# Moving the norms of a gated unit among its u and v products

**Profile.** One profiled execution on the slowest core, in us unless ns is written; L12 is line 12 of the kernel. 1 busy time (PEld: TensorE's weight loads), 2 busy tenths in 40 slices (PEclk: granted clock), 3 DMA queues, 4 the chain that ended last, 5 costly groups with the idle time before them and its releaser, 6 DMA issues.

```text
span 3984.4 us, 56611 instructions; the slowest of 8 cores (3954.1 to 3984.4 us)
## 1 busy us (share of the span) xinstructions
PE 3775.4 (95%) x18402; PEld 1742.8 (44%) x18402; DVE 1587.2 (40%) x2439; ACT 1445.7 (36%) x1880; POOL 465.6 (12%) x453
## 2 busy tenths in 40 slices
PE   6598999999999999999999999989999999999998
PEld 2344444444444444444444444444444444444443
DVE  3463433323323366542122235556666221221655
ACT  0265677777777777711111100012222111111000
POOL 2000000000000022210000012234443000000111
PEclk9799999999999999999999999999999999999999
DMA  7654345353452478753333268853335333222664
GB/s 127 141 125 107 97 113 131 100 127 99 108 131 84 132 210 228 200 130 80 72 85 82 71 141 226 227 131 92 100 103 126 89 78 73 69 54 85 201 191 134
DMA packets 411305, 488.02 MB, mean 122 GB/s; under 512 B 128434, under 2 KB 278770, under 8 KB 409076
## 3 DMA queue, kind: packets, MB, share of 16 engines
q1 hardware_dynamic: 386332, 418.08, 37.5%
q0 software_dynamic: 24688, 66.32, 10.4%
HBM read 377.17 MB, written 148.64 MB: 132 GB/s over the span
## 4 chain that ended last, share of the span: by engine, by line
PE 79%; DVE 7%; DMA 4%; issue 4%; SPq 2%; POOL 2%; ACT 2%; DVEq 0%; POOLq 0%; ACTq 0%
PE bpair L205 79%; POOL arena L673 2%; DVE arena L667 1%; DVE arena L698 1%; DVE arena L670 1%; SPq L457 1%; ACT arena L1134 1%; DMA arena<-KT_s 1%; SPq L471 1%; DVE arena L715 1%; DMA arena<-mixT_s 1%; DMA arena<-w_in 1%; DMA V_s<-arena 1%; DVE arena L853 0%; DMA arena<-xTown 0%
## 5 line engine op out<-in xcount | busy, mean ns | idle before, releaser
L205 PE MATMUL bpair<-arena 128*128 128x512 bf16 (+4 forms) x18402 | 3775.4, 367 | 194.7 <-DMA arena<-KT_s 35.5
L205 PEld LDWEIGHTS bpair<-arena 128*128 128x128 bf16 (+2 forms) x18402 | 1742.8, 98 | 2226.8 <-issue 300.2
L900 ACT ACTIVATE arena<-bpair 128x1024 bf16<-128x1024 f32 (+3 forms) x1152 | 1047.2, 952 | 452.8 <-PE bpair L205 447.2
L972 DVE TENSOR_TENSOR arena<-bpair,arena 128x512 bf16<-128x512 f32 x352 | 243.1, 691 | 936.6 <-PE bpair L205 935.8
L971 ACT ACTIVATE arena<-bpair 128x512 bf16<-128x512 f32 x352 | 210.2, 597 | 1021.5 <-PE bpair L205 997.9
L673 POOL TENSOR_TENSOR arena<-arena 128x1 f32<-128x1 f32 x160 | 198.2, 1239 | 1183.2 <-DVE arena L672 1183.2
L698 DVE SCALAR_TENSOR_TENSOR arena<-arena,bpair 128x512 f32<-128x512 f32 x256 | 174.7, 685 | 364.7 <-PE bpair L205 358.9
L853 DVE RECIPROCAL arena<-arena 64x128 f32<-64x128 f32 x256 | 221.2, 911 | 5.8
L715 DVE SCALAR_TENSOR_TENSOR arena<-arena 128x1024 f32<-128x1024 f32 x128 | 164.4, 1284 | 69.9 <-POOL arena L673 69.7
L711 DVE SCALAR_TENSOR_TENSOR arena<-arena 128x1024 f32<-128x1024 f32 x128 | 163.2, 1275 | 0.2 <-issue 0.2
L667 DVE BATCH_NORM_STATS2 arena<-arena 128x6 f32<-128x512 f32 x160 | 110.8, 692 | 87.1 <-ACT arena L1134 77.7
(11 more groups left out here) (60 smaller groups left out, 495.1 us busy)
## 6 DMA issues: line engine op xcount, KB each, us to landing
arena<-V_s SPq DMA_DIRECT2D x288, 256.0 KB, 4.4
x_s<-arena SPq DMA_DIRECT2D x96, 512.0 KB, 3.1
arena<-x_s SPq DMA_DIRECT2D x96, 512.0 KB, 4.5
aT_s<-arena SPq DMA_DIRECT2D x172, 256.0 KB, 2.5
arena<-KT_s SPq DMA_DIRECT2D x288, 140.0 KB
arena<-aT_s SPq DMA_DIRECT2D x32, 1152.0 KB, 7.8
arena<-ffn_w POOLq DMA_DIRECT2D x44, 512.0 KB, 5.9
V_s<-arena SPq DMA_DIRECT2D x32, 512.0 KB, 7.4
```

The lines of the kernel that those rows point to most:

```text
L205: return lambda e: e.matmul(out, lhsT=lhsT, rhs=rhs, start=start, stop=stop, skip_group_check=True)
L900: S.add('act', lambda e: e.activation(out=pT[idx % 3].b3(2, 512)[:, :, c0:512], in_=bp[:, :].rearrange("p (u t) -> p u t", u=2)[:, :, c0:5 ...
L972: S.add('dve', lambda e: e.tensor_tensor(out=at.b[:, hf * 512:(hf + 1) * 512], in0=bu, in1=sgt.b, op=ALU.mult), reads=[buk, sgt.k()], writ ...
```

**Starting point.**

- median of 3 runs: 3991.19 us (3981.15 to 4063.51)
- profiled execution: 3986.0 us
- its span, slowest core: 3984.4 us (cores 3954.1 to 3984.4)
- PE busy: 3775.4 us, 95%
- DVE busy: 1587.2 us, 40%
- ACT busy: 1445.7 us, 36%
- POOL busy: 465.6 us, 12%
- mean granted clock of TensorE, slowest core: 0.981

**Task.**

```python
def layer_norm(x, g, b):
    mu = jnp.mean(x, axis=-1, keepdims=True)
    var = jnp.mean(jnp.square(x - mu), axis=-1, keepdims=True)
    return (x - mu) * lax.rsqrt(var + LN_EPS) * g + b

def gmlp_mixer(x, w_in, v_ln_g, v_ln_b, w_s, b_s, w_out):
    uv = jax.nn.gelu(x @ w_in, approximate=False)      # x: (4, 8192, 1024), w_in: (1024, 2048)
    u, v = jnp.split(uv, 2, axis=-1)
    v = layer_norm(v, v_ln_g, v_ln_b)
    vb = v.reshape(bsz, nc, 128, 8, 128)               # blocks of 128 positions, 8 groups
    w = jnp.where(mask[None], w_s, 0)                  # chunk-causal mask
    s = jnp.einsum('gij,bcjgd->bcigd', w, vb) + b_s.T[None, None, :, :, None]
    return (u * s.reshape(bsz, s_len, 1024)) @ w_out

x = layer_norm(ALPHA * x + gmlp_mixer(...), mix_ln_g[1], mix_ln_b[1])
x = layer_norm(ALPHA * x + swiglu(...), ffn_ln_g[1], ffn_ln_b[1])
```

**Patch.** Four blocks' residuals are loaded ahead instead of two. The norm of an output block is cut into two: `fin_a` (statistics and gain) and `fin_b` (bias, cast, store, next load, transpose). They are no longer queued in `g_out`, but one block later in order: blocks 0 and 1 of a tile among the u products that follow its `g_out`, blocks 2 and 3 among the next v products. The last six norms go into `g_out(7)` and the start of the next feed-forward. The norm of v is cut too: a block's statistics are queued behind the Gelu of the next block, and its Identity and gain behind them, the last block's inside the `g_out` that follows. In tile 0 four u groups come ahead of the v products and four behind them, with the constants between. Three of the eight loads of `Wuv` are issued four blocks later in the preceding stage.

```diff
--- before.py
+++ after.py
@@ -1078,7 +1078,7 @@
         a_load(F0, 1, 1)
 
         def hook_c1(g):
-            if g >= 2 and late:
+            if g >= 6 and late:
                 late.pop(0)()
             if g == 16:
                 ld(gbv.k(), gbv.f, vln_g[0:1, :].broadcast_to([128, D]), 'gbv')
@@ -1118,13 +1118,43 @@
                       reads=[src.k(x) for x in ks], writes=[tl.k(r)], dkey=('row', i))
 
         ln3 = LNOut(F0['Z'], F0['xb'] + xb3, gb1, x2_s, 'x2', x3_s, 'x3', X3, 3)
-        ln3.load()
-        ln3.load()
+        for _ in range(4):
+            ln3.load()
         u3 = uT.f3(8, 512)
         g3 = gst.b3(8, 512)
 
+        held3 = []
+
+        def fin_a(g):
+
+            p = ln3.pieces(g)
+            for fn in p[:3]:
+                fn()
+            held3.append(p[3])
+
+        def fin_b():
+            held3.pop(0)()
+            ln3.store()
+            ln3.load()
+            if len(ln3.pend) > 1:
+                ln3.transpose()
+
+        def v_norm_a(b):
+            v = vs[b % 3]
+            return (b, v, stats(v.f, v.k()))
+
+        def v_norm_b(b, v, sc):
+            mv, rs, nbt = sc['mv'], sc['rs'], sc['nb']
+            S.add('dve', lambda e: e.tensor_scalar(out=nbt.f[:, 0:1], in0=mv.f[:, 0:1], scalar1=-1.0, scalar2=rs.f[:, 0:1], op0=ALU.mult, op1=ALU.mult),
+                  reads=[mv.k(), rs.k()], writes=[nbt.k()])
+            S.add('act', lambda e: e.activation(out=v.f, in_=v.f, func=AF.Identity, bias=nbt.f[:, 0:1], scale=rs.f[:, 0:1]),
+                  reads=[v.k(), rs.k(), nbt.k()], writes=[v.k()])
+            S.add('pool', lambda e: e.tensor_tensor(out=vln[b].b, in0=v.f, in1=gbv.f, op=ALU.mult), reads=[v.k(), gbv.k()], writes=[vln[b].k()])
+
         def g_v(t):
+
             x3 = X2[t].b3(8, 512)
+            g0 = 4 * (t - 2)
             for b in range(4):
                 v = vs[b % 3]
                 for hf in range(2):
@@ -1134,25 +1164,30 @@
                     S.add('act', lambda e, bk=bk, hf=hf, v=v: e.activation(out=v.f[:, hf * 512:(hf + 1) * 512], in_=bk, func=AF.Gelu), reads=[bkk], writes=[v.k()])
                 if ln2.pend and b == 2:
                     ln2.transpose()
-                sc = stats(v.f, v.k())
-                mv, rs, nbt = sc['mv'], sc['rs'], sc['nb']
-                S.add('dve', lambda e, mv=mv, rs=rs, nbt=nbt: e.tensor_scalar(out=nbt.f[:, 0:1], in0=mv.f[:, 0:1], scalar1=-1.0, scalar2=rs.f[:, 0:1], op0=ALU.mult, op1=ALU.mult),
-                      reads=[mv.k(), rs.k()], writes=[nbt.k()])
-                S.add('act', lambda e, v=v, rs=rs, nbt=nbt: e.activation(out=v.f, in_=v.f, func=AF.Identity, bias=nbt.f[:, 0:1], scale=rs.f[:, 0:1]),
-                      reads=[v.k(), rs.k(), nbt.k()], writes=[v.k()])
-                S.add('pool', lambda e, v=v, b=b: e.tensor_tensor(out=vln[b].b, in0=v.f, in1=gbv.f, op=ALU.mult), reads=[v.k(), gbv.k()], writes=[vln[b].k()])
-
-        def g_u(t):
+                if b == 0 and t >= 2:
+                    fin_a(g0 + 2)
+                if b >= 1:
+                    vn = v_norm_a(b - 1)
+                    if t >= 2:
+                        if b == 2:
+                            fin_a(g0 + 3)
+                        else:
+                            fin_b()
+                    v_norm_b(*vn)
+            return v_norm_a(3)
+
+        def g_u(t, cs_):
             x3 = X2[t].b3(8, 512)
-            for c in range(8):
+            for c in cs_:
                 bk, bkk = nb()
                 S.add('pe', [mm(bk, Wuv[kc].b[:, c * 128:(c + 1) * 128], x3[:, kc, :], kc == 0, kc == 7) for kc in range(KC)],
                       reads=[X2[t].k(b) for b in range(4)] + [w.k() for w in Wuv], writes=[bkk])
                 S.add('act', lambda e, bk=bk, c=c: e.activation(out=u3[:, c, :], in_=bk, func=AF.Gelu), reads=[bkk], writes=[uT.k(c)])
-                if c % 2 == 1 and ln3.pend:
-                    ln3.transpose()
-                if t == 0 and c == 3:
-                    spatial_consts()
+                if t >= 1:
+                    if c in (1, 4):
+                        fin_a(4 * (t - 1) + c // 3)
+                    if c in (2, 5):
+                        fin_b()
 
         def g_spatial(t):
             for b in range(4):
@@ -1169,44 +1204,51 @@
                                                                               in1=u3[:, hf * 4:(hf + 1) * 4, b * 128:(b + 1) * 128], op=ALU.mult),
                           reads=[bkk] + [uT.k(hf * 4 + q) for q in range(4)], writes=[gst.k(b, hf)])
 
-        def g_out(t):
+        def g_out(t, vn):
             for b in range(4):
                 g = 4 * t + b
-                ln3.store()
-                ln3.load()
+                if t == 7 and b < 3:
+                    if b:
+                        fin_b()
+                    if b < 2:
+                        fin_a(26 + b)
                 for hf in range(2):
                     bk, bkk = nb()
                     S.add('pe', [mm(bk, g3[:, c, b * 128:(b + 1) * 128], Wo1[c].b[:, hf * 512:(hf + 1) * 512], c == 0, c == 7) for c in range(KC)],
                           reads=[gst.k(b, 0), gst.k(b, 1)] + [w.k() for w in Wo1], writes=[bkk])
                     ln3.half(g, hf, bk, bkk)
-                if b > 0:
-                    ln3.post(g - 1)
-                if b == 3:
-                    ln3.post(g)
-
-        for t in range(9):
-            if t < 8:
-                g_v(t)
+                if b == 0 and vn is not None:
+                    v_norm_b(*vn)
+
+        g_u(0, range(4))
+        v_norm_b(*g_v(0))
+        spatial_consts()
+        g_u(0, range(4, 8))
+        g_spatial(0)
+        for t in range(1, 8):
+            vn = g_v(t)
             if t == 7:
                 w1_load(1, 0)
                 w1_load(1, 1)
-            if t >= 1:
-                g_out(t - 1)
-            if t < 8:
-                g_u(t)
-                g_spatial(t)
+            g_out(t - 1, vn)
+            g_u(t, range(8))
+            g_spatial(t)
+        g_out(7, None)
+        rest3 = []
+        for i in range(28, 32):
+            rest3 += [lambda i=i: fin_a(i), fin_b]
 
 
         ln4 = LNOut(F1['Z'], F1['xb'], F1['gb'], x3_s, 'x3', out, 'out', None, 1)
 
         def tail_step():
-            if ln3.stores:
-                ln3.store()
-            if ln3.pend:
+            if rest3:
+                rest3.pop(0)()
+            elif ln3.pend:
                 ln3.transpose()
 
-        tail1 = {(0, t): tail_step for t in range(2, 7)}
-        tail1.update({(1, t): tail_step for t in range(1, 4)})
+        tail1 = {(0, t): tail_step for t in range(0, 7)}
+        tail1.update({(1, t): tail_step for t in range(0, 5)})
         ffn_in(1, X3, F1, tail1, ffn_hooks(1, F1, ffn_g[1:2, :], ffn_b[1:2, :], ln4, []))
         assert not ln3.pend and not ln3.stores
         a_load(F1, 0, 1)
```

**Forecast.** The prediction took PE to bound the gated unit, so only PE's gaps, about 46 us, could be won. Savings of 27.5 + 5 + 2 = 34 us took 3991 to 3957 us, range 3940 to 3982.

**Effect.** The kernel now needs 1.6% less time.

The kernel after took 3929.15 us (median of four executions, lowest 3923.46) against 3986.17 us before (lowest 3978.73). The ratio is 0.9844, with a 95% interval of 0.9809 to 0.9878. The forecast was 3957 us with a range from 3940 to 3982, so the gain of about 57 us was larger than the range allowed.

The account below looks back on a forecast made before the run.

Parts of the forecast that it names:

- 27.5 + 5 + 2 = 34 us: Gated unit, PE's gaps: 27.5 us behind the product with u, 5 in tile 0, 2 behind L698.
- The seven gaps, 27.5 us, should go: Gated unit, ends of spatial products: PE's recurring 3.74 us wait per tile behind the product with u vanishes, saving 27.5 us.
- 9 us of norms under 13.9 us of u products: Gated unit, DVE: two output norms, about 9 us, fit under the u products, leaving DVE free when spatial products start.
- 13.6 us of waits to shrink to 8.5: Tile 0: waits behind u's Gelu (10.3 us) and the constants' rows (3.3) shrink to about 8.5, saving 5.
- 5 us until the constants' matmul: Tile 0, after the last v block: PE waits about 5 us for its statistics, the power and the mask's cast.
- The waits behind L698: Gated unit: of PE's 4.3 us there, perhaps 2 go, as g_out has no statistics between its halves.
- The other side: Gated unit, v products: 16.5 us of statistics and norms delay g_out's evictions, constants stall PE 15 us; 3993 us, no separate chance.

**Why the prediction fell short of the gain.**

The main cause of the gain: in the kernel before, the norms of four output blocks were queued on DVE ahead of the product with u, so PE waited 3.7 to 4.7 us for a bank at the end of each spatial part, 27.5 us in seven tiles, and came back each time at half of its clock, which cost about 12 to 14 us more. Moving these norms to later places, with four residuals loaded ahead and nothing else of the change, brought the kernel to 0.989 of its time (0.9873 to 0.9908) and the gated unit from about 424 to 381 us. The whole change brought 0.9844, and 377 us.

The step of the forecast that failed is its sum, 27.5 + 5 + 2 = 34 us (3991 to 3957 us, lower bound 3940). It priced each gap of PE at its own length, and so put the clock behind the gaps at nothing, and it put the moved weight loads at nothing. In the profiled pair these two gave 13.7 and 11.0 us; the waits themselves, forecast at 34 us, gave 32.9.

- **"The seven gaps, 27.5 us, should go" was right.** No wait behind the product with u is left on any of the eight cores. DVE is idle for 3.93 us before the first spatial product reaches it, in line with the count of 9 us of norms under 13.9 us of u products.
- **The term that was left out: the clock behind the gaps.** The forecast counted a gap at its own length. But the granted clock was 0.5 for 3.4 us (in one tile 6.8) as PE resumed, in all seven tiles; over the gated unit 37.5 us at half clock fell to 10.2, worth 27.3 / 2 = 13.7 us, or 11.8 us where only the time in which PE was busy is counted. PE's busy time shows it directly: 378.3 us before, 364.4 after, for the same 2057 matmuls. The test is a kernel after in which DVE repeats the first product with u of each tile six times, so that PE waits again. On one core of it two tiles stand behind the same wait of 2.66 us: their 256 matmuls took 46.58 us with a half-clock stretch and 45.17 without. The profile before had the hint: a mean granted clock of 0.97 instead of 1.00 in a stretch of 50 us that holds one such gap. The Trainium skill, page "TensorE: Matmul & The Clock Gate", section "HAM oscillation — how this bites in real kernels", prices throttled time at its length times (1 - 1.2/2.4), that is one half. By that rule the gated unit of that core, with 20.5 us more at half clock, should lose 10.3 us beyond its waits, and the trace agrees to within about 1 us: it grew by 33.1 us, 22.7 of it waits, with up to 1.2 us of the rest not from the clock.
- **Tile 0 was taken too well.** The forecast wanted 13.6 us of waits to shrink to 8.5, with 5 us until the constants' matmul. That wait was 9.8 us, and 2.7 followed, 12.5 in all, so about 1 us was won instead of 5. Each block's power on POOL now has to wait there for the gain of the block before it (2.34 us), so v's chain advances by about 4.7 us a block, less than the 5.5 us before but more than PE's 3.5 us of products, and the constants' operations stand behind the last block's on DVE (power at 2652.13 and 2656.89, the gain between them at 2654.60). The 10.2 us at half clock in this tile did not change either.
- **The waits behind L698**, 4.3 us, went altogether, where 2 us were counted.
- **A part of the diff was passed over.** The forecast gave nothing to the weight loads that move from block 2 to block 6 of the stage before. With them early, in three profiled executions, 17 of 24 cores waited in layer 0's feed-forward for aT, its intermediate loaded back from memory, for up to 10.2 us; with them late, in four executions, none of 32 did. In the profiled pair this part of the span fell from 944.4 to 933.4 us on the slowest cores. What it is worth in the time of the kernel is less sure, since it strikes other cores in other executions. With the loads alone moved in the kernel before, the slowest core of a die was 8.6 us shorter (medians of five and thirteen dies); with them alone put back in the kernel after it was 7.0 us longer (seven and three dies).
- **The sum by the traces** for the slowest cores: 32.9 us of waits in the gated unit and 13.7 for its clock make 46.6, where 46.8 were measured. With 11.0 in layer 0's feed-forward and 1.5 in layer 1's, less 5.6 us by which attention ended later on the core that happened to be slowest, that is, but for rounding, the measured difference of the spans, 53.8 us. The forecast had 34.
- **The other side did not come.** The forecast's rival had the norms among the v products hold back the evictions of the output products, for a time of 3993 us (its own terms, 15 us instead of 13.6, add up to 3992). No wait behind an output product's eviction is left. The sharper worry, that norms among the v products need v to be normalized a block behind, fell too: without that and the rest of the change the stage was only 4 us longer.

What stays open: why one wait of 2.66 us brought a stretch at half clock and the next of the same length none, about 2 us of PE's busy time in the gated unit, and how much of the 57 us the weight loads gave.

**What to carry to other kernels.**

Price a gap of PE by the matmuls behind it as well: look at the granted clock in short stretches after a wait, and add half of the time that PE is busy at the lower clock. Compare PE's busy time for the same matmuls before and after; if it falls, the clock was part of the price. And read the small lines of a diff against the whole trace: a load moved in an earlier stage can give some us of its own (here 7 to 9, beside about 47 in the stage that the change is named after), by way of an in-order queue that no longer holds up another load.

**What the hardware showed that was not expected.**

- Gaps of the same length, 2.66 us, in the same kernel and on the same core, either did or did not bring a stretch at 1.2 GHz; with such a gap put into every tile the gated unit took 401.3 to 403.5 us on five cores and 409.9 to 410.0 on three. Gaps of 3.73 us and more between two tiles brought one each time (56 of 56 in the kernel before), gaps of 0.8 to 1.9 us never (none of 32 on four cores). Between them no length decides: a gap of 3.70 us in the first tile of one core brought none.
- A DMA transpose that held SP's queue for 1.24 us in one kernel held it for 12.5 and 13.8 us in two others, where POOL had issued two weight loads of 512 KB just before it. The loads are not enough for that: on other cores the same transpose behind them took as little as 3.1 us.
